# Two tiles through the input weight's column blocks together, shared casts, and five places for the sample states

**Profile.** One profiled execution on the slowest core, in us unless ns is written; L12 is line 12 of the kernel. 1 busy time (PEld: TensorE's weight loads), 2 busy tenths in 40 slices (PEclk: granted clock), 3 DMA queues, 4 the chain that ended last, 5 costly groups with the idle time before them and its releaser, 6 DMA issues.

```text
span 1042.2 us, 19879 instructions; the slowest of 8 cores (1018.2 to 1042.2 us)
## 1 busy us (share of the span) xinstructions
PE 893.6 (86%) x6883; PEld 540.6 (52%) x6959; DVE 445.8 (43%) x676; ACT 433.3 (42%) x776; POOL 290.0 (28%) x305
## 2 busy tenths in 40 slices
PE   0569999999999972899999999998749987569996
PEld 0437676676776731554465456444424444334673
DVE  3466887877868742111241133113311235321321
ACT  2227877868878631331152134114512233211321
POOL 0014554655645530130031013002422015410120
PEclk9769999999999986899999999998978999979999
DMA  7963465467673498773567448834677745774792
GB/s 251 339 227 55 69 102 83 62 103 99 90 115 46 63 203 210 240 266 134 173 207 304 162 163 263 334 131 167 177 240 204 259 166 171 233 225 159 222 355 90
DMA packets 60484, 186.62 MB, mean 179 GB/s; under 512 B 4386, under 2 KB 38306, under 8 KB 45220
## 3 DMA queue, kind: packets, MB, share of 16 engines
q1 hardware_dynamic: 59540, 166.47, 47.9%
q0 software_dynamic: 848, 18.88, 15.4%
HBM read 186.38 MB, written 36.70 MB: 214 GB/s over the span
## 4 chain that ended last, share of the span: by engine, by line
PE 59%; DMA 16%; issue 7%; ACT 7%; DVE 5%; SPq 2%; POOL 1%; DVEq 0%; ACTq 0%; POOLq 0%
PE ps L883 22%; PE ps L863 18%; PE ps L604 9%; DMA wf<-w_in 5%; PE ps L780 5%; DMA nffn<-nffn 3%; DMA srs<-S0f 3%; DMA shs<-S0f 3%; DMA y<-Xb 1%; PE ps L608 1%; ACT hT L1210 1%; POOL Sr L510 1%; DVE rt L1002 1%; SPq L403 1%; DVE rt L1003 1%
## 5 line engine op out<-in xcount | busy, mean ns | idle before, releaser
L863 PE MATMUL ps<-h2T,wring 128*128 128x384 bf16 (+1 forms) x1536 | 257.0, 330 | 5.3 <-DVE S0f L1090 3.7
L883 PE MATMUL ps<-wring,aT 128*128 128x512 bf16 x1061 | 237.5, 379 | 1.8 <-issue 0.3
L579 POOL TENSOR_TENSOR aT<-rl 128x384 bf16<-128x384 f32 (+1 forms) x96 | 84.1, 876 | 456.8 <-ACT rl L1378 448.1
L863 PEld LDWEIGHTS ps<-h2T,wring 128*128 128x128 bf16 x1536 | 153.9, 101 | 95.5 <-issue 18.1
L883 PEld LDWEIGHTS ps<-wring,aT 128*128 128x128 bf16 x1088 | 105.9, 98 | 126.6 <-issue 1.1
L1378 ACT ACTIVATE rl<-ps 128x384 f32<-128x384 f32 (+1 forms) x192 | 89.6, 471 | 189.9 <-PE ps L863 189.4
L604 PE MATMUL ps<-hT,win 128*128 128x128 bf16 x2176 | 138.2, 224 | 27.1 <-ACT hT L1210 14.1
L604 PEld LDWEIGHTS ps<-hT,win 128*128 128x128 bf16 x2176 | 129.8, 101 | 35.1 <-issue 35.1
L608 PE MATMUL ps<-win,hT 128*128 128x512 bf16 x526 | 130.6, 393 | 14.8 <-DVE win L934 11.5
L1125 DVE TENSOR_TENSOR aT<-rl 128x384 bf16<-128x384 f32 (+1 forms) x96 | 59.4, 626 | 184.5 <-ACT rl L1378 184.5
L608 PEld LDWEIGHTS ps<-win,hT 128*128 128x128 bf16 x544 | 50.8, 100 | 71.9 <-issue 19.0
(11 more groups left out here) (125 smaller groups left out, 1038.2 us busy)
## 6 DMA issues: line engine op xcount, KB each, us to landing
wring<-wu_s SPq DMA_DIRECT2D x48, 1024.0 KB, 5.1
wring<-wd_s SPq DMA_DIRECT2D x48, 1024.0 KB, 7.8
wf<-w_in SPq DMA_DIRECT2D x16, 1024.0 KB, 11.1
xt<-x SPq DMA_DIRECT2D x17, 512.0 KB, 4.0
Xb<-x SPq DMA_DIRECT2D x17, 512.0 KB, 5.9
y<-Xb SPq DMA_DIRECT2D x17, 512.0 KB, 8.3
wu_s<-w_up POOLq DMA_DIRECT2D x8, 1024.0 KB, 12.8
wd_s<-w_down POOLq DMA_DIRECT2D x8, 1024.0 KB, 14.0
```

Source lines behind the costliest of these rows:

```text
L579: g.tensor_tensor(out=aT[:, f, 0:n], in0=rl[m % 4][:, 0:n], in1=rl[m % 4][:, 0:n], op=ALU.mult).then_inc(g_aT, 1)
L863: mm = pe.matmul(ps[bank][:, 0:n], lhsT=wup[w % NR][:, kc, (f % 4) * 128:(f % 4 + 1) * 128], rhs=h2T[:, kc, 0:n], start=kc == 0, stop=kc == 7)
L883: mm = pe.matmul(ps[2 * l + half], lhsT=aT[:, 4 * q + f, l * 128:(l + 1) * 128], rhs=wdn[w % NR][:, f, half * 512:(half + 1) * 512], start ...
```

**Old kernel.**

| | before |
|---|---|
| median of the runs | 1042.02 us |
| profiled execution | 1043.81 us, span 1042.2 us on the slowest core (others from 1018.2 us) |
| TensorE busy with matmuls | 893.6 us, 86% |
| VectorE, ScalarE, GpSimd busy | 445.8, 433.3, 290.0 us |
| chain that ended last | TensorE 59%, DMA 16%, issue 7%, ScalarE 7%, VectorE 5% |
| DMA in the chain, parts | w_in pieces 5%, nffn 3%, state stores srs 3%, shs 3%, y 1% |
| DMA rate in the first three slices of 26 us | 251, 339, 227 GB/s |
| software DMA queue (stage) | 15.4% of the 16 engines' span |
| granted TensorE clock, mean of the core | 0.944 |

**Reference program.**

```python
def mixer(h, pos, s_ret, s_hg, w_in, ...):
    proj = h @ w_in                      # 1024 -> 8 blocks of 512 columns
    rq, rk, rv, rg, hq, hf, hi, hg = split(proj)
    # 4 retention heads: rotary q and k, decay per head, chunkwise recurrence
    # 4 HGRN2 heads: f = lb + (1 - lb) * sigmoid(hf), k = 1 - f, chunkwise recurrence
    # per-head RMSNorm, swish gates, output projection w_out
    return o @ w_out, s_ret_new, s_hg_new
...
x = x + mixer(rmsnorm(x), ...)
x = x + square(relu(rmsnorm(x) @ w_up)) @ w_down      # 1024 -> 4096 -> 1024
y = rmsnorm(x)
```

**Modification.** Tiles 0 and 1 are both projected on each column block before the next block is taken. ScalarE casts every second piece of w_in. The buffers B1 and B4 are doubled for this, scanm is filled by GpSimd instead of loaded, and only the first two tiles' part of the rotary table cs is loaded ahead of the last w_in pieces (tile 2's x too). The mixing of tile 0 is spread over the later blocks and tile 2. GpSimd issues two stage transfers per tile instead of one. In the second part S0f has five places, the state load goes ahead of the store in each step, the state update goes ahead of the squared ReLU on VectorE, and the y stores and x loads are issued at pieces 7 and 10 in place of 9.

```diff
@@ SyncE, w_in
-                    sp.wait_ge(v_win, n - 3)
+                    sp.wait_ge(a_win if n % 2 else v_win, n // 2 - 1)
...
-            load_consts(((gtab, gtab_d), (masks, masks_d), (scanm, scanm_d), (nwT, nwT_d), (epsr[0:2], epsr_d), (rowm, rowm_d), (cs, cs_d)), d_cst)
-            for n in range(4, 16):
+            for n in range(4, 8):
                 load_win(n)
-            for i in range(2, NT):
+            load_consts(((gtab, gtab_d), (masks, masks_d), (nwT, nwT_d), (epsr[0:2], epsr_d), (rowm, rowm_d),
+                         (cs[:, :, 0:2, :], cs_d[:, :, 0:2, :])), d_cst)
+            for n in range(8, 12):
+                load_win(n)
+            load_x_mixer(2)
+            for n in range(12, 16):
+                load_win(n)
+            load_consts(((cs[:, :, 2:NT, :], cs_d[:, :, 2:NT, :]),), d_cs)
+            for i in range(3, NT):
                 load_x_mixer(i)
@@ SyncE, load_state and the ring loop
-                if u >= 4:
-                    sp.wait_ge(d_s1[u % 4], 16 * (u // 4))
+                if u >= 5:
+                    sp.wait_ge(d_s1[u % 5], 16 * (u // 5))
+                elif u == 4:
+                    sp.wait_ge(d_st, 32)
...
-                    for u in range(4):
+                    for u in range(5):
                         load_state(u)
                 for half in range(2):
                     u = n - 16 * SAMPLE[half] - 7
                     if 0 <= u < 8:
+                        if u >= 1 and 8 * half + u + 4 < 16:
+                            load_state(8 * half + u + 4)
                         store_state(8 * half + u)
-                        if half == 0 or u < 4:
-                            load_state(8 * half + u + 4)
-                if k == 9:
-                    if b >= 1:
-                        store_y(b - 1)
-                    if b + 1 < NB:
-                        load_x(b + 1)
+                    if u == 8 and half == 0:
+                        load_state(12)
+                if k == 7 and b >= 1:
+                    store_y(b - 1)
+                if k == 10 and b + 1 < NB:
+                    load_x(b + 1)
@@ GpSimd
-                if i == 0:
-                    g.wait_ge(v_win, 16)
-                    stage(17)
-                else:
-                    stage(i - 1)
-            stage(16)
+            g.wait_ge(v_win, 8)
+            g.wait_ge(a_win, 8)
+            stage(0)
+            stage(1)
...
+            for i in range(2, NT):
...
+                stage(2 * i - 2)
+                stage(2 * i - 1)
@@ TensorE
             h_transposes(0)
-            for i in range(NT):
+            proj(0, 0)
+            h_transposes(1)
+            proj(1, 0)
+            for n in range(1, 6):
+                proj(0, n)
+                proj(1, n)
+            qk_transposes(0)
+            kt_transposes(0)
+            proj(0, 6)
+            scores_ret(0)
+            proj(1, 6)
+            scores_hg(0)
+            update_ret(0)
+            proj(0, 7)
+            h_transposes(2)
+            out_ret(0)
+            update_hg(0, 0)
+            proj(1, 7)
+            for i in range(2, NT):
                 j = i - 1
                 proj(i, 0)
+                if i == 2:
+                    sums_ret(0)
+                    out_hg(0)
+                    update_hg(0, 1)
...
@@ VectorE, blocks 3 and 4
                 for f in range(0, 32, 2):
-                    squared_relu(b, f)
                     if b in SAMPLE and f >= 2:
                         sample_states(8 * SAMPLE.index(b) + (f - 2) // 4, f // 2 % 2 ^ 1)
+                    squared_relu(b, f)
@@ ScalarE
+            def cast_win(n):
+                a.wait_ge(d_wf[n % 4], 16 * (n // 4 + 1))
+                for k in range(4):
+                    kc = 4 * (n % 2) + k
+                    op = a.activation(out=win[n // 2][:, kc, :], in_=wf[n % 4][:, k, :], func=AF.Copy, scale=nmixT[:, kc:kc + 1])
+                op.then_inc(a_win, 1)
...
             square_x(0)
+            copy_hT(0)
+            cast_win(1)
             square_x(1)
-            copy_hT(0)
-            for i in range(NT):
+            copy_hT(1)
+            a.preload_act_table_set("silu_and_others")
+            tanh_f(0)
+            cast_win(3)
+            tanh_f(1)
...
```

More of the change, by code:

```diff
@@ L125, in build_nc @@
         rowm = A("rowm", [16], F32)
+        at_S = A.at
         Sr = A("Sr", [4, 128], F32)
@@ L163, in build_nc @@
         gateh.append(A("gateh1", [512], F32))
-        B1 = A("B1", [512], F32)
+        B1 = [A(f"B1_{k}", [512], F32) for k in range(2)]
         B2.append(A("B2_1", [512], F32))
         B3 = A("B3", [512], F32)
-        B4 = A("B4", [512], F32)
+        B4 = [A(f"B4_{k}", [512], F32) for k in range(2)]
         qtT.append(A("qtT1", [4, 128], BF16))
@@ L181, in build_nc @@
         assert A2.at <= at_ogT + 8 * 12 * 128 * 2
+        S0f.append(Places(nc, at_S)("S0f4", [8, 128], F32))
         A3 = Places(nc, at_win)
@@ L220, in build_nc @@
         v_win = sem("v_win")
+        a_win = sem("a_win")
+        g_scanm = sem("g_scanm")
+        d_cs = sem("d_cs")
         d_c0 = sem("d_c0")
@@ L283, in build_nc @@
         a_c = sem("a_c")
-        d_s0 = [sem(f"d_s0_{k}") for k in range(4)]
-        d_s1 = [sem(f"d_s1_{k}") for k in range(4)]
+        d_s0 = [sem(f"d_s0_{k}") for k in range(5)]
+        d_s1 = [sem(f"d_s1_{k}") for k in range(5)]
         a_s0b = sem("a_s0b")
@@ L316, in build_nc @@
         v_y = sem("v_y")
-        NCST = 7
+        NCST = 6
         FREE = {5: a_tanh, 4: a_silq, 3: a_gate, 7: a_gateh, 0: v_rotq, 1: v_rotk, 2: v_vp, 6: a_vph}
[L320 to L323, removed]
+        ORDER = [(i, n) for n in range(8) for i in range(2)] + [(i, n) for i in range(2, NT) for n in range(8)]
+        bank_of = {(i, CB_ORDER[n]): RING[k % 3] for k, (i, n) in enumerate(ORDER)}
+        before = {ORDER[k]: ORDER[k - 3] for k in range(3, len(ORDER))}
         first = [sum(len(b) for b in BLOCKS[:k]) for k in range(len(BLOCKS) + 1)]
@@ L395, in store_state @@
                     sp.wait_ge(v_s1, u - 7)
-                sp.dma_start(out=dst[8 * half:8 * half + 8, h, :, :].rearrange("j p v -> p j v"), in_=S0f[u % 4]).then_inc(d_s1[u % 4], 16)
+                sp.dma_start(out=dst[8 * half:8 * half + 8, h, :, :].rearrange("j p v -> p j v"), in_=S0f[u % 5]).then_inc(d_s1[u % 5], 16)
             def load_x(b):
@@ L455, in _ @@
                     if 0 <= u < 8:
+                        if u >= 1 and 8 * half + u + 4 < 16:
+                            load_state(8 * half + u + 4)
                         store_state(8 * half + u)
-                        if half == 0 or u < 4:
-                            load_state(8 * half + u + 4)
-                if k == 9:
-                    if b >= 1:
-                        store_y(b - 1)
-                    if b + 1 < NB:
-                        load_x(b + 1)
+                    if u == 8 and half == 0:
[4 more added lines that the diff above has]
+                    load_x(b + 1)
             store_y(NB - 1)
             sp.wait_ge(d_st, 32)
-            for k in range(4):
-                sp.wait_ge(d_s1[k], 64)
+            for k in range(5):
+                sp.wait_ge(d_s1[k], 16 * len(range(k, 16, 5)))
             for k in range(2):
@@ L479, in _ @@
             g.memset(Sbh[1], 0.0).then_inc(g_init, 1)
+            g.memset(scanm, 1.0).then_inc(g_scanm, 1)
+            g.wait_ge(g_scanm, 1)
+            g.memset(scanm[:, 0, :].rearrange("p (c t) -> p c t", t=64)[:, :, 0:1], 0.0).then_inc(g_scanm, 1)
+            g.memset(scanm[:, 1, :].rearrange("p (c t) -> p c t", t=8)[:, :, 0:1], 0.0).then_inc(g_scanm, 1)
             def stage(n):
@@ L528, in normed_hg @@
                                 op=ALU.mult).then_inc(g_ogh, 1)
-            for i in range(NT):
-                j = i - 1
-                if i == 0:
[L533 to L536, removed]
+            g.wait_ge(d_cst, 16 * NCST)
+            rotated_q(0)
+            rotated_k(0)
+            rotated_q(1)
+            rotated_k(1)
+            decayed_ret(0)
+            decayed_hg(0, 0)
+            g.wait_ge(v_win, 8)
+            g.wait_ge(a_win, 8)
+            stage(0)
+            stage(1)
+            decayed_hg(0, 1)
+            normed_ret(0)
+            normed_hg(0)
+            for i in range(2, NT):
+                j = i - 1
+                decayed_ret(j)
+                decayed_hg(j, 0)
                 rotated_q(i)
-                if j >= 0:
-                    normed_ret(j)
+                normed_ret(j)
                 rotated_k(i)
[L541 to L544, removed]
-                    g.wait_ge(v_win, 16)
-                    stage(17)
-                else:
-                    stage(i - 1)
-            stage(16)
+                decayed_hg(j, 1)
+                normed_hg(j)
+                stage(2 * i - 2)
+                stage(2 * i - 1)
             def expanded(u, k):
@@ L592, in proj @@
                 if i == 0:
```

(187 more changed lines are left out.)

6 lines of the change are left out of this document (1 added, 5 removed).

**After the run.** The edit saved 4.5% of the run time.

The change makes the kernel faster: the ratio to the kernel before is 0.955, with a 95% interval of 0.9512 to 0.9587. Of 1042 us that is about 47 us. Of four runs, 996.93 and 994.67 us count; in the other two the cores of one die or of both had a lower granted clock, so the median of all four says nothing.

The account below looks back on a forecast made before the run. The prediction took TensorE to be held up by w_in loading, the mask wait between the parts, and state casts and updates in blocks 3 and 4. Gains of 14 + 15 + 36 + 3 = 68 us gave 974 us, range 953 to 1000.

Parts of the forecast that it names:

- Sample states: Blocks 3 and 4: five places with load ahead of store, and VectorE's new order, remove 36 of 45.8 us of TensorE waits.
- the clock's term: TensorE's clock falls less after shorter waits, which may give 3 us more.
- Loading w_in: Start of the kernel: tile 1 projected while blocks land and fewer table bytes loaded there, put at 14 us of gain.
- tile 2 should begin about where tile 1 began: Loading stretch: with tile 1 done while the blocks land, tile 2 begins near tile 1's former start, 72.82 us.
- 8 us taken back behind the last block: Loading stretch: last projections of both tiles, tile 0's late mixing and TensorE working in pieces cost about 8 us.
- Staging: Between the parts: two stage transfers per tile end around tile 9, removing most of a 16.5 us mask wait: 15 us.
- the full DMA engines: Tiles, slower case: two stage transfers take 18.9 us of DMA time in a tile of 18.9 us.
- the way to the slower side: Whole kernel: full DMA engines, late x, lost loading gain and lock-step state queue give about 1065 us; slower by over 0.5%: 0.03.
- late x: Tiles, slower case: x arrives late by some 8 us in each of eight tiles.
- the engines that wait for one another in the loading stretch: Start, slower case: the loading stretch loses its gain to waits between the engines.
- state queue in lock step: Blocks 3 and 4, slower case: the state queue stays in lock step with its stores.

**Why the prediction was right or wrong.**

The forecast was 974 us (953 to 1000) for a kernel of 1042 us, as the sum of 14 us from the loading of w_in, 15 us between the two parts, 36 us from the waits of the sample states and 3 us from the clock. By the ratio the time is 0.955 of 1042, or 995 us: inside the range, but two terms gave almost nothing and one was too small. That the time still lies in the range, 5 us from its upper end, is partly luck.

**Main cause.** The 47 us come from blocks 3 and 4, where the sample states pass through. Their two up-projections took 86.0 and 85.7 us before and take 61.8 and 60.6 us now. With only the second part of the change (five places, loads ahead of stores, update ahead of the squared ReLU, y stores and x loads moved) the kernel took 0.9554 of the time before, and with the whole change 0.955; both are known to 0.4%. The first matmul of block 0's up-projection stands at 421.07 us before and at 421.93 us after.

**Sample states: right, with the clock's term too small.** The forecast said that the state loads wait behind the landing of a store, that VectorE makes the updates too late, and that 36 of 45.8 us of waits and 3 us of clock would go. The stretch behind 421 us became 47.7 us shorter. In the two up-projections 37.0 us of waits went, and the matmuls were busy for 12 us less at a granted clock of 0.94 and 0.97 instead of 0.84 and 0.88; 3 us was the clock's term, and that was the one too small. The 36 us came out of a larger stock than the forecast had read: it took the longest row of waits for updates, 17.1 us, and left out three shorter ones of 11.0 us together. The two edits help each other: five places and the queue's order alone gave 28.1 us (0.973), the order on VectorE alone 9.8 us (0.9906), both 46.5 us. With the places alone the waits for state casts were gone and those for updates stayed (30.6 us, 28.1 before). With the order alone the waits for updates fell to 10.4 us, but those for state casts rose from 28.7 to 37.8 us. A step needs a load and an update; while the loads were late, half of what was won at the updates turned into waits for loads.

**Loading w_in: wrong.** The failed step is "tile 2 should begin about where tile 1 began", with 8 us taken back behind the last block. The first ScalarE activation of tile 2, its tanh, began at 98.62 us, 3.2 us later than before, so the 14 us of gain were a loss of 3.2. I had taken the transfers as what bounds that stretch after the change as well. In its place a ring of program orders set the pace: ScalarE's cast of a block stands behind the gate activations of the block before, these wait for two projections, and the projections wait for a cast. Casts began at 36.94, 46.84 and 57.69 us, some 10 us per block, and the DMA share from 50 to 70 us was 0.59 where it had been 0.87. With each of ScalarE's casts moved ahead of one block's activations, tile 2 began 7.7 us earlier and the kernel took 0.9469 of the time before. That is 4.5 us earlier than before the change; no run accounts for the other 9.5 of the 14 us. ScalarE's last cast waited for a transfer in that run and began at 72.91 us, 5.4 us later than the last cast before the change.

**Staging: right between the parts, wrong in the tiles.** The forecast expected 15 us between the parts, because two stage transfers per tile end early and the norm weights nffn, which VectorE needs there, then land early. That stretch (tanh of tile 16 to block 0) fell from 62.1 to 37.3 us, 24.7 us of gain. But the tiles from 2 to 16 took 286.0 instead of 263.6 us, a loss of 22.4 us that the sum left out; the full DMA engines stood in the forecast only as the way to the slower side, and there through late x. What came was something else: TensorE stopped for 3.3 to 3.9 us at a time in the middle of its projections, with no semaphore behind it, while the DMA share was 0.95. The four tiles with such a stop make up 21 of the 22.4 us. With two transfers per tile as the only edit to the kernel before, the same stops came (12.9 us in three, up to 5.5 us), the last tile was 28.1 us later, and the time was 1.0006 of that before. With one transfer per tile in the changed kernel the stops were gone but for one of 2.0 us, which fell where the DMA share was 0.91, and the kernel took 0.9463 of the time before.

**The sum.** The start gave -3.2 us, the tiles and the stretch behind them 24.7 - 22.4 = 2.3 us, the second part 47.7 us: 46.8 us in place of 68. Of the forecast's way to the slower side, the full DMA engines and the engines that wait for one another in the loading stretch came, and they took the first part's gain; its late x and its state queue in lock step did not come.

**What stays open.** That the stops are waits for TensorE's own instructions rests on the times of transfers; no run took the instruction traffic away. In the trace after the change each of four stops (from 158.50, 202.98, 228.87 and 253.16 us) has a transfer of 16,384 bytes on the queue that the profile calls "instruction" starting within it, at 159.63, 204.35, 229.06 and 254.30 us, and TensorE goes on 1.2 to 1.5 us after that transfer has ended. The other cores bear this out: between 104 and 345 us the eight cores after the change have 38 such stops of over 1 us, and each ends 0.7 to 1.7 us after the end of such a transfer, although these come only about every 10 us. With two stage transfers per tile as the only edit it is so for all of 44 stops. The kernel before has as many of these transfers and no such stop, so the transfers alone don't stop TensorE. How full DMA engines make them late is not shown. The Trainium skill, "Runtime: NRT & Kernel Launch", section "Instruction fetch mechanics", states that the sequencer refills its instructions in 16 KiB blocks by its own DMA queue, and that the cost of crossing a block's boundary is "mostly hidden". The size agrees with the transfers of 16,384 bytes; "hidden" agrees with the tiles at a DMA share of 0.42 and not with those at 0.95, if the reading is right.

**What to carry to other kernels.**

When several engines hand a ring of buffers round, look for all waits of one step before pricing one of them: places and order gave 28 and 10 us alone and 46.5 us together. Add up a wait over all places of the program where it stands: 17.1 us in one row were 28.1 us in four. When a cast moves to another engine, its place in that engine's program counts for as much as its duration: behind work that needs the cast's own result, it turns a transfer-bound stretch into a serial one. Background transfers that are cheap at half load can cost as much as they bring when they fill the DMA engines, so the trace should be read for stops that no semaphore ends.

**What the hardware showed that was not expected.**

With the DMA engines at 0.95 to 0.98, TensorE stopped four to five times for 2.1 to 5.5 us inside the tiles, with no semaphore behind the stops. Between 115 and 250 us, at a share of 0.42, it had no such stop in a kernel of the same program otherwise. After a stop the clock is lower for a while: four matmuls of 128 columns took 0.43 us instead of 0.22 us, and the granted clock over 115 to 250 us was 0.95 with the stops and 1.00 without them.
